# Weight rings of three main and four own pieces in place of four and three

**Trace summary.** How to read it: one execution, slowest core, us unless ns; L and a number is a source line. 1 busy time by engine, 2 the same in 40 slices (tenths; PEclk the granted TensorE clock), 3 DMA queues, 4 the chain that set the end, 5 groups by cost and what they waited for, 6 DMA issues and landing times.

```text
span 1285.1 us, 16285 instructions; the slowest of 8 cores (1266.2 to 1285.1 us)
## 1 busy us (share of the span) xinstructions
PE 1158.4 (90%) x5952; PEld 964.2 (75%) x5952; DVE 789.0 (61%) x1968; ACT 504.9 (39%) x887; POOL 418.2 (33%) x320
## 2 busy tenths in 40 slices
PE   5376786699999999999999999999999999998796
PEld 3354565687888788888888888888888888887574
DVE  3898976945855585558545852385238623861567
ACT  6676562132424242325232423242324232421645
POOL 1212132421354134412451244124412441242334
PEclk9798897789999999999999999999999999997889
DMA  8989712232144215421443132114211321145464
GB/s 279 319 271 310 262 49 85 91 107 82 48 150 141 90 42 155 140 91 42 144 143 99 42 123 83 49 42 124 82 48 43 123 83 48 43 122 174 150 228 153
DMA packets 61041, 157.48 MB, mean 123 GB/s; under 512 B 7305, under 2 KB 7305, under 8 KB 55457
## 3 DMA queue, kind: packets, MB, share of 16 engines
q1 hardware_dynamic: 60962, 156.44, 37.9%
HBM read 155.30 MB, written 1.12 MB: 122 GB/s over the span
## 4 chain that ended last, share of the span: by engine, by line
PE 72%; DVE 15%; ACT 5%; DMA 5%; issue 2%; POOL 1%; SPq 0%; ACTq 0%; DVEq 0%; POOLq 0%
PE ps L653 47%; PE ps L700 5%; DVE ada L1186 4%; DMA own_raw<-in_w_own 2%; PE ps L697 2%; PE ps L754 2%; PE ps L740 2%; DMA ada<-in_w_mod 2%; PE ps L826 1%; PE ps L750 1%; DVE small L1382 1%; DVE wo_lo L1508 1%; PE ps L814 1%; PE ps L627 1%; PE ps L848 1%
## 5 line engine op out<-in xcount | busy, mean ns | idle before, releaser
L653 PE MATMUL ps<-h_hi,wr_hi 128*128 128x512 f32 x1008 | 342.0, 421 | 36.1 <-DVE h_lo L1199 30.6
L653 PE MATMUL ps<-h_lo,wr_hi 128*128 128x512 f32 x1008 | 318.5, 398 | 0.0
L653 PE MATMUL ps<-h_hi,wr_lo 128*128 128x512 f32 x1008 | 315.4, 394 | 0.0
L567 POOL TENSOR_TENSOR wr_lo<-w_raw,wr_hi 128x512 fp32r<-128x512 f32 x120 | 163.5, 1363 | 454.2 <-ACT wr_hi L914 454.2
L572 POOL TENSOR_TENSOR own_lo<-own_raw,own_hi 128x512 fp32r<-128x512 f32 x128 | 172.0, 1350 | 249.8 <-ACT own_hi L922 249.7
L653 PEld LDWEIGHTS ps<-h_hi,wr_hi 128*128 128x128 f32 x1008 | 176.4, 193 | 70.3 <-issue 51.3
L653 PEld LDWEIGHTS ps<-h_hi,wr_lo 128*128 128x128 f32 x1008 | 192.0, 191 | 44.1
L653 PEld LDWEIGHTS ps<-h_lo,wr_hi 128*128 128x128 f32 x1008 | 192.4, 191 | 43.0
L922 ACT ACTIVATE own_hi<-own_raw 128x512 fp32r<-128x512 f32 x128 | 80.8, 632 | 301.0 <-DMA own_raw<-in_w_own 300.7
L914 ACT ACTIVATE wr_hi<-w_raw 128x512 fp32r<-128x512 f32 x120 | 74.7, 624 | 88.1 <-DMA w_raw<-in_w_main 87.9
L1020 ACT ACTIVATE small<-ps 128x128 f32<-128x128 f32 x64 | 17.7, 277 | 204.5 <-PE ps L769 204.5
(11 more groups left out here) (242 smaller groups left out, 1913.5 us busy)
## 6 DMA issues: line engine op xcount, KB each, us to landing
ada<-in_w_mod SPq DMA_DIRECT2D x32, 1024.0 KB, 14.5
own_raw<-in_w_own SPq DMA_DIRECT2D x128, 256.0 KB, 2.9
w_raw<-in_w_main SPq DMA_DIRECT2D x126, 256.0 KB, 2.5
mixed<-in_w_gate SPq DMA_DIRECT2D x64, 256.0 KB, 3.3
wo_raw<-in_w_out SPq DMA_DIRECT2D x32, 512.0 KB, 5.2
x_rows<-in_x_all SPq DMA_DIRECT2D x8, 1024.0 KB, 16.4
rows_bc<-rows_scratch SPq DMA_DIRECT2D x16, 512.0 KB, 4.4
own_raw<-in_w_main SPq DMA_DIRECT2D x6, 256.0 KB, 10.4
```

The source lines that it names most:

```text
L567: pool.tensor_tensor(wr_lo[:, i % 4, :, :], w_raw[:, i % 4, :, :], wr_hi[:, i % 4, :, :].bitcast(F32), ALU.subtract).then_inc(w_lo, 1)
L653: mm = pe.matmul(half(to, g), w, half(h[:, kt, :], g), start=(kt == 0 and n == 0), stop=(kt == KT - 1 and n == 2))
```

**Starting point.**

- time, median of 3 runs: 1283.66 us (1280.74 to 1305.72)
- profiled execution: time / span of the slowest core: 1286.86 us / 1285.1 us
- TensorE matmuls busy: 1158.4 us (90%)
- VectorE / ScalarE / GpSimd busy: 61% / 39% / 33%
- low part of a main piece, GpSimd: 120 times, mean 1363 ns
- low part of an own piece, GpSimd: 128 times, mean 1350 ns
- high part of an own piece, ScalarE: 128 times, mean 632 ns
- load of an own piece: 256 KB, median 2.9 us to landing
- load of a main piece: 256 KB, median 2.5 us to landing
- load of an output weight: 512 KB, median 5.2 us to landing

**Computes.**

```python
h = rmsnorm(x, norm_g) * (1.0 + scale[:, None, :]) + shift[:, None, :]   # 1024 x 2048
p = h @ w_in                                                           # 8 heads x 8 tiles of 128 columns, and gates
fq, fk, fv, fz, ff, gq, gk, gv, gz, ga, gb = split_cols(p)
fox_o = forgetting_attention(fq, fk, fv, ff, ...) * silu(fz)
gdn_o = gated_deltanet(gq, gk, gv, ga, gb, ...) * silu(gz)
x = x + gate[:, None, :] * (concat([fox_o, gdn_o]) @ w_out)
return rmsnorm(x, final_g)
```

**Modification.** The main ring has three places in place of four, the own ring four in place of three; the memory of both together stays the same. Main pieces are loaded two ahead (before: three) and split one ahead, in the second slot of a piece (before: two ahead, in its first slot). Ahead of the loop only main pieces 0 and 1 are loaded and only piece 0 is split. Own pieces are loaded three slots ahead (before: two), the first four of a head in slot 11, and these four are split together in slot 14.

```diff
+    W_RING, OWN_RING = 3, 4
...
-        w_raw = sb("w_raw", [P, 4, 4, P], F32, begin)
-        own_raw = sb("own_raw", [P, 3, HALF], F32, begin)
+        w_raw = sb("w_raw", [P, W_RING, 4, P], F32, begin)
+        own_raw = sb("own_raw", [P, OWN_RING, HALF], F32, begin)
...
             k = slot - KT + ahead
             if k == -2:
-                return range(3)
-            if k < 3 or ahead:
-                return (k,) if 3 <= k < KT else ()
+                return range(OWN_RING)
+            if k < OWN_RING or ahead:
+                return (k,) if OWN_RING <= k < KT else ()
...
             def load_piece(i):
-                if i >= 4:
-                    sp.wait_ge(w_used, i - 3)
-                elif i < 3:
+                if i >= W_RING:
+                    sp.wait_ge(w_used, i - W_RING + 1)
+                else:
                     sp.wait_ge(begin_used, 7 + i)
...
             def load_own(o):
-                if o >= 3:
-                    sp.wait_ge(own_used, o - 2)
-                else:
+                if o >= OWN_RING:
+                    sp.wait_ge(own_used, o - OWN_RING + 1)
+                elif o < 3:
                     sp.wait_ge(begin_used, 10 + o)
...
-            for i in range(3):
+            for i in range(2):
                 load_piece(i)
...
-                    if slot % 4 == 0 and piece_at(m, slot) + 3 < LAST_PIECE:
-                        load_piece(piece_at(m, slot) + 3)
-                    for k in own_ahead(slot, 2):
+                    if slot % 4 == 0 and piece_at(m, slot) + 2 < LAST_PIECE:
+                        load_piece(piece_at(m, slot) + 2)
+                    for k in own_ahead(slot, 3):
                         load_own(KT * m + k)
...
             split_piece(0)
-            split_piece(1)
...
-                    if slot % 4 == 0 and piece_at(m, slot) + 2 < LAST_PIECE:
-                        split_piece(piece_at(m, slot) + 2)
+                    if slot % 4 == 1 and piece_at(m, slot) + 1 < LAST_PIECE:
+                        split_piece(piece_at(m, slot) + 1)
```

More of the change, by code:

```diff
@@ L102, in hybrid_block @@
         xT = sb("xT", [P, KT, SEQ], F32, begin)
-        w_raw = sb("w_raw", [P, 4, 4, P], F32, begin)
-        own_raw = sb("own_raw", [P, 3, HALF], F32, begin)
+        w_raw = sb("w_raw", [P, W_RING, 4, P], F32, begin)
+        own_raw = sb("own_raw", [P, OWN_RING, HALF], F32, begin)
         x_rows = sb("x_rows", [P, NB, D], F32, begin)
-        sb("begin_pad_w", [P, 4 * HALF + 3 * HALF], F32, begin)
+        sb("begin_pad_w", [P, (W_RING + OWN_RING) * HALF], F32, begin)
         ada = sb("ada", [P, 6, D], F32, begin)
@@ L115, in hybrid_block @@
         h_lo = sb("h_lo", [P, KT, SEQ], F32R, main)
-        wr_lo = sb("wr_lo", [P, 4, 4, P], F32R, main)
-        own_lo = sb("own_lo", [P, 3, HALF], F32R, main)
+        wr_lo = sb("wr_lo", [P, W_RING, 4, P], F32R, main)
+        own_lo = sb("own_lo", [P, OWN_RING, HALF], F32R, main)
         h_hi = sb("h_hi", [P, KT, SEQ], F32R, main)
-        wr_hi = sb("wr_hi", [P, 4, 4, P], F32R, main)
-        own_hi = sb("own_hi", [P, 3, HALF], F32R, main)
+        wr_hi = sb("wr_hi", [P, W_RING, 4, P], F32R, main)
+        own_hi = sb("own_hi", [P, OWN_RING, HALF], F32R, main)
         key_or_t = [sb("key_or_t0", [P, SEQ], F32, main), sb("key_or_t1", [P, SEQ], F32, main)]
@@ L143, in hybrid_block @@
         gate_all = sb("gate_all", [P, D], F32, tail)
-        sb("tail_pad", [P, 4 * HALF + 3 * HALF], F32, tail)
+        sb("tail_pad", [P, (W_RING + OWN_RING) * HALF], F32, tail)
         wo_hi = sb("wo_hi", [P, 8, 2 * HALF], F32R, tail)
@@ L304, in hybrid_block @@
         begin_loaded = [sem(f"begin_loaded{i}") for i in range(2)]
-        w_loaded = [sem(f"w_loaded{i}") for i in range(4)]
-        own_loaded = [sem(f"own_loaded{i}") for i in range(3)]
+        w_loaded = [sem(f"w_loaded{i}") for i in range(W_RING)]
+        own_loaded = [sem(f"own_loaded{i}") for i in range(OWN_RING)]
         gate_loaded = [sem(f"gate_loaded{i}") for i in range(2)]
@@ L431, in load_piece @@
             def load_piece(i):
-                if i >= 4:
-                    sp.wait_ge(w_used, i - 3)
-                elif i < 3:
+                if i >= W_RING:
+                    sp.wait_ge(w_used, i - W_RING + 1)
+                else:
                     sp.wait_ge(begin_used, 7 + i)
-                sp.dma_start(w_raw[:, i % 4, :, :].rearrange("p a b -> p (a b)"),
-                             w_main[3 + i // 4][:, i % 4 * HALF:(i % 4 + 1) * HALF]).then_inc(w_loaded[i % 4], 16)
+                sp.dma_start(w_raw[:, i % W_RING, :, :].rearrange("p a b -> p (a b)"),
+                             w_main[3 + i // 4][:, i % 4 * HALF:(i % 4 + 1) * HALF]).then_inc(w_loaded[i % W_RING], 16)
             def load_own(o):
-                if o >= 3:
-                    sp.wait_ge(own_used, o - 2)
-                else:
+                if o >= OWN_RING:
+                    sp.wait_ge(own_used, o - OWN_RING + 1)
+                elif o < 3:
                     sp.wait_ge(begin_used, 10 + o)
-                sp.dma_start(own_raw[:, o % 3, :], w_own[o // KT][:, o % KT, :]).then_inc(own_loaded[o % 3], 16)
+                sp.dma_start(own_raw[:, o % OWN_RING, :], w_own[o // KT][:, o % KT, :])\
+                    .then_inc(own_loaded[o % OWN_RING], 16)
             for to, src in ((cols, cols_in), (convw, convw_in), (valid_sb, valid), (gatecol, gatevec_in)):
@@ L566, in split_piece @@
                 pool.wait_ge(w_hi, i + 1)
-                pool.tensor_tensor(wr_lo[:, i % 4, :, :], w_raw[:, i % 4, :, :], wr_hi[:, i % 4, :, :].bitcast(F32),
-                                   ALU.subtract).then_inc(w_lo, 1)
+                pool.tensor_tensor(wr_lo[:, i % W_RING, :, :], w_raw[:, i % W_RING, :, :],
+                                   wr_hi[:, i % W_RING, :, :].bitcast(F32), ALU.subtract).then_inc(w_lo, 1)
             def split_own(o):
                 pool.wait_ge(own_hi_done, o + 1)
-                pool.tensor_tensor(own_lo[:, o % 3, :], own_raw[:, o % 3, :], own_hi[:, o % 3, :].bitcast(F32),
-                                   ALU.subtract).then_inc(own_lo_done, 1)
+                pool.tensor_tensor(own_lo[:, o % OWN_RING, :], own_raw[:, o % OWN_RING, :],
+                                   own_hi[:, o % OWN_RING, :].bitcast(F32), ALU.subtract).then_inc(own_lo_done, 1)
             def split_begin(i):
@@ L685, in project @@
                     pair_taken(m, tile)
-                tile_step(tile_pair(m, tile), wr_hi[:, i % 4, kt % 4, :], wr_lo[:, i % 4, kt % 4, :], kt, w_used)
+                tile_step(tile_pair(m, tile), wr_hi[:, i % W_RING, kt % 4, :],
+                          wr_lo[:, i % W_RING, kt % 4, :], kt, w_used)
             def own_step(m, kt):
@@ L694, in own_step @@
                     pe.wait_ge(fox_taken, 2 * m + 1)
-                hi, lo = own_hi[:, o % 3, :], own_lo[:, o % 3, :]
+                hi, lo = own_hi[:, o % OWN_RING, :], own_lo[:, o % OWN_RING, :]
                 for n, (w, h) in enumerate(((hi, h_hi), (hi, h_lo), (lo, h_hi))):
@@ L908, in split_piece @@
             def split_piece(i):
[L909 to L912, removed]
+                act.wait_ge(w_loaded[i % W_RING], 16 * (i // W_RING + 1))
+                if i >= W_RING:
+                    act.wait_ge(w_used, i - W_RING + 1)
+                else:
                     act.wait_ge(begin_used, 7 + i)
-                act.activation(wr_hi[:, i % 4, :, :], w_raw[:, i % 4, :, :], ACT.Copy).then_inc(w_hi, 1)
+                act.activation(wr_hi[:, i % W_RING, :, :], w_raw[:, i % W_RING, :, :], ACT.Copy).then_inc(w_hi, 1)
             def split_own(o):
[L917 to L920, removed]
+                act.wait_ge(own_loaded[o % OWN_RING], 16 * (o // OWN_RING + 1))
+                if o >= OWN_RING:
+                    act.wait_ge(own_used, o - OWN_RING + 1)
+                elif o < 3:
                     act.wait_ge(begin_used, 10 + o)
-                act.activation(own_hi[:, o % 3, :], own_raw[:, o % 3, :], ACT.Copy).then_inc(own_hi_done, 1)
+                act.activation(own_hi[:, o % OWN_RING, :], own_raw[:, o % OWN_RING, :], ACT.Copy).then_inc(own_hi_done, 1)
             def split_begin(i):
```

**After the run.** The kernel now needs 1.1% less time.

The changed kernel takes 1269.49 us (median of 4 runs, lowest 1268.43) against 1285.11 us for the kernel before beside it; the ratio is 0.9891, 95% interval 0.9861 to 0.9921. That is 15.6 us less, of which 7.7 us had been forecast.

The account below looks back on a forecast made before the run. TensorE was taken to bound the eight-head loop, busy 90% of the span, starved only by own pieces. From 1283.7 us, 6 us (last head) and 2 us (heads 1 to 6) came off: about 1276 us, range 1267 to 1286.

Parts of the forecast that it names:

- The last head: Last head, own slots to column sums: loading own pieces one slot earlier wins back some 6 of 10.8 us lost.
- The traffic stays: Last head: output weights still load beside the own pieces, so only some 6 of the 10.8 us come back.
- Heads 1 to 6: Own waits there are small, as loading holds narrowly; the fourth own place adds a gain of 2 us.
- The start: First head: main piece 1, split late, stalls TensorE 5 us, swallowed by the following 7.7 us wait for VectorE's gates.
- The main ring of three: Main pieces after piece 1 keep three slots, 4 us at least, for 2 us of splitting.
- The other side: ScalarE and GpSimd split late behind VectorE waits; TensorE stalls 1 to 2 us every head, matmuls slow: about 1294 us.

**Why the prediction was right, and what it left out.**

The time lay in the forecast range (1267 to 1286 us) and moved the forecast way, but by 15.6 us in place of 7.7.

**The main cause** is the fourth place in the ring of own weights (those of the core's own 128 rows) together with the earlier load into it: it takes away most of TensorE's waits for own weights in the last head, where the output weights load at the same time. It is read from two steps. With the shorter main ring, its later loads and its later splits, but three own places, the kernel took 0.9994 (0.9972 to 1.0016) of the time before: the heads got shorter (medians over cores: 916.0 to 910.5 us), but slots 9 to 28 of the last head got longer (47.0 to 51.2 us). The fourth place and the earlier load on top of that bring the ratio to 0.9891. They leave the heads as they are (910.3 us) and take the last head's slots to 45.4 us. The fourth place alone is not enough: with the load left two slots ahead the ratio was 0.9949, and six of eight cores had the stall of the last head. With all of the change but the place of the main splits the ratio was 0.9905 (0.9871 to 0.9940), so most of the gain does not need it.

**The last head** (forecast: it takes 10.8 us more than the head before it for the same slots, and 6 of these come back). The mechanism was right and the size too small: on the slowest core the stretch from slot 10 to slot 28 went from 55.5 to 46.7 us, 8.8 us. That the output weights cause the stall is shown: loaded later, with the rest as before, no core took more than 46 us for slots 9 to 28, and the stretch from slot 10 took 44.7 us on core 5. Of the loss of 10.8 us on the slowest core 4.3 us were waits of TensorE for own pieces; the other 6.5 us were matmuls, busy for 51.2 us in place of 44.7. The granted clock of the stretch was 0.88 before and 1.00 after. The Trainium skill ("TensorE: Matmul & The Clock Gate", What's actually happening) says that an array which has been idle is clocked at 1.2 GHz in place of 2.4; the traces agree in kind, not wait by wait. Three cores, each of another kernel with the stall, waited 3.8 to 4.3 us in all for own pieces there and stand at 0.88 to 0.93, and two cores with 1.5 us or none stand at 1.00. But core 0 of the kernel before waited 3.7 us, 2.2 us at most at a time, and stands at 1.00; its stretch took 49.6 us. Before, four cores took 48 to 56 us for slots 9 to 28 and four under 46, and the slowest core was the one with 56. The metric is the slowest core, so a stall that strikes only some cores counts nearly in full.

**"The traffic stays"** was right. On the slowest core own transfers in the last head took up to 9.75 us before and up to 15.06 us after; what grew was the time in hand. The Trainium skill ("DMA: Bandwidth & Descriptors", Queues, rings and completion order) says that each DMA engine consumes its descriptors in ring order; what this would do here agrees with the kernel whose own loads stood one output weight of 512 KB further back: its ratio of 0.9949 against 0.9891 is some 7 us of the gain lost.

**Heads 1 to 6** (forecast: 2 us, from the fourth own place). This was the step that failed, in its size and in its reason. The seven head periods took 916.0 us before and 910.3 us after (medians over cores), 5.7 us less, and with three own places and the rest of the change they already took 910.5 us. So the fourth place brought 0.2 us there, although TensorE's waits for own pieces (1.5 to 4.4 us a core in the heads between the first and the last) are gone only with it and the earlier load. A larger part comes from the split's place, which the forecast had only looked at as a risk: in slot 32 ScalarE's split of 0.62 us used to run ahead of the copy that TensorE's next tile waits for, and now it runs behind it. Each head gets 0.52 us shorter (128.25 to 127.73 us), up to 3.6 us over the seven. This is shown both ways: moved alone in the kernel before, the shortest period fell to 127.74 us; moved back in the changed kernel, it rose to 128.25 us. The row for TensorE's wait for that copy (0.5 us, six times) is the same before and after, since the own step ahead of it also ended sooner, and so hid the gain. With the split alone moved the seven periods took 913.8 us (median over cores), other disturbances included; the rest, down to 910.5 us, came with the shorter main ring and its later loads, by a mechanism that no run took apart.

**The start** (forecast: a stall of 5 us in front of a wait of 7.7 us, no cost). Right: the stall measured 4.7 us, the wait of 7.7 us vanished, and the first vT transposes came at 212.0 us in place of 212.4. With main piece 1 split ahead of the heads again they came at 213.2 us.

**The main ring of three** (forecast: later pieces keep three slots, enough for 2 us of splitting). Right in heads 1 to 6: no wait for a split main piece shows there. But the last load of a main piece, 256 KB, now stands in slot 20 of the last head, among the output weights. With three own places and the rest of the change the last head's slots 9 to 28 were over 46 us on all eight cores, against four before. Whether this load is the reason is not shown: with nothing changed but the place of the splits it was already seven cores (median 47.9 us against 51.2).

**The other side** (forecast as the strongest way: the late split reached behind other waits, 1 to 2 us a head, 1294 us) did not happen: the late split made the heads shorter.

**The tail** was in no term of the forecast, and is open in part. From slot 28 of the last head to the end the changed kernel takes 93.3 us (median over cores) in place of 97.6, and so does every kernel with four own places (92.8 to 93.9), while those with three take 95.8 to 98.1. On the slowest cores it is only 1.5 us (98.7 to 97.2 us). The traces place more than half of the difference of the medians: from the column sums of slot 28 to the first output matmul it takes 15.8 us before and 13.2 us after (medians over cores). The chain of waits of the kernel before, core 5, and the wait of TensorE at its end:

```profile
1190.63 4.04 DMA own_raw<-in_w_own
1194.69 0.05 ACT own_hi L922
...
1195.23 1.05 ACT wo_hi L1083
1196.30 1.45 DVE wo_lo L1508
1197.75 0.26 DVE small L1431
```

```profile
1198.07 0.79 PE L769 MATMUL ps<-small,g_u 128*128 128x128 f32 x2 [2.53 <-DVE small L1431]
```

The last own load holds up ScalarE, ScalarE the split of an output weight, and this VectorE, for which TensorE then waits. That last wait stands on every core of the kernels with three own places (1.1 to 4.8 us) and on none of those with four. The link is read from the chain; no run isolated it.

**What to carry to other kernels.**

A buffer more may bring its full gain only if its load also moves ahead of the transfers that it competes with (here a ratio of 0.9949 without that move and 0.9891 with it); check both. When an operation that feeds a later stage shares an engine with one that TensorE waits for at once, put the feeder behind it: a 0.6 us split in the wrong slot cost 0.5 us in every head and stood in the profile under another name. With the slowest core as the metric, look at all cores: a stall which only some of them have is worth nearly its full length, and a gain on every core can be lost again on the slowest.

**What the runs showed of the hardware.**

An own transfer of 256 KB, 4.0 us in the median of the changed kernel's slowest core, took up to 15.06 us there while 512 KB loads were under way; the other seven cores ran the same program, and their longest in the same slots was 8.4 to 11.2 us. On the slowest core of the kernel before, waits of TensorE of 4.3 us went with 6.5 us more in slower matmuls: the stretch ran at a granted clock of 0.88 and took 55.5 us, against 44.7 us at 1.00 in the kernel with later output weights. Another core of the same execution waited 3.7 us, kept a clock of 1.00 and took 49.6 us.
